# The first and the last expert's gate and up weights loaded before the router has chosen, in a one-core hybrid trunk layer

**Profiler page.** How to read it: one execution, slowest core, us unless ns; L and a number is a source line. 1 busy time by engine, 2 the same in 40 slices (tenths; PEclk the granted TensorE clock), 3 DMA queues, 4 the chain that set the end, 5 groups by cost and what they waited for, 6 DMA issues and landing times.

```text
span 1158.4 us, 15405 instructions
## 1 busy us (share of the span) xinstructions
PE 995.8 (86%) x6060; PEld 506.9 (44%) x6060; DVE 451.9 (39%) x801; ACT 215.5 (19%) x410; POOL 124.4 (11%) x138
## 2 busy tenths in 40 slices
PE   4797999999999988899888999942699999999910
PEld 1585345555555444655456444421233333333300
DVE  5553110510104199958676222245022212222137
ACT  5300100011002320565464111110001000010011
POOL 1001000000000011200100122211000000000046
PEclk9898999999999999789899999975899999999965
DMA  9727740100101000007100010017977657647566
GB/s 386 275 81 221 190 145 8 55 30 27 54 1 55 0 2 3 2 1 301 63 1 1 10 45 36 37 55 285 377 282 298 241 194 300 235 173 306 211 222 249
DMA packets 47071, 158.11 MB, mean 136 GB/s; under 512 B 3178, under 2 KB 27770, under 8 KB 41507
## 3 DMA queue, kind: packets, MB, share of 16 engines
q1 hardware_dynamic: 32864, 98.09, 22.6%
q10 hardware_dynamic: 6628, 33.24, 7.5%
q0 software_dynamic: 7520, 25.95, 6.9%
HBM read 227.26 MB, written 21.23 MB: 215 GB/s over the span
## 4 chain that ended last, share of the span: by engine, by line
PE 80%; DVE 10%; DMA 3%; issue 3%; POOL 2%; ACT 2%; ACTq 0%; SPq 0%; DVEq 0%; POOLq 0%
PE psum L1404 17%; PE psum L1782 14%; PE psum L1701 10%; PE psum L1769 7%; PE psum L1400 7%; PE psum L1398 3%; PE psum L1616 2%; PE psum L1645 2%; PE psum L1757 2%; DMA region_d<-in_gate_up 2%; POOL region_a L521 2%; PE psum L1366 1%; PE psum L1658 1%; PE psum L1620 1%; ACT region_d L672 1%
## 5 line engine op out<-in xcount | busy, mean ns | idle before, releaser
L1404 PE MATMUL psum<-region_b,region_c 128*128 128x512 f32 x480 | 210.5, 597 | 0.0
L1404 PEld LDWEIGHTS psum<-region_b,region_c 128*128 128x128 f32 x480 | 90.7, 191 | 111.1 <-issue 110.4
L1782 PE MATMUL psum<-region_d,region_c 128*64 128x512 f32 x384 | 87.5, 609 | 8.8 <-DMA region_d<-in_gate_up 8.8
L1782 PE MATMUL psum<-region_a,region_c 128*64 128x512 f32 x384 | 86.8, 605 | 0.9 <-ACT region_c L740 0.9
L1701 PE MATMUL psum<-region_c,region_d 128*128 128x512 f32 x192 | 86.9, 596 | 0.0
L1400 PE MATMUL psum<-region_c,region_b 128*128 128x384 f32 (+1 forms) x256 | 83.6, 489 | 0.0
L1278 DVE TENSOR_TENSOR region_d<-region_d,psum 128x256 f32<-128x256 f32 x24 | 10.1, 421 | 164.4 <-ACT region_d L750 164.4
L1400 PEld LDWEIGHTS psum<-region_c,region_b 128*128 128x128 f32 x256 | 48.5, 190 | 34.2 <-issue 0.2
L1272 DVE TENSOR_TENSOR region_c<-psum,region_e 128x1024 f32<-128x1024 f32 x24 | 29.4, 1224 | 71.4 <-PE psum L1769 71.4
L750 ACT ACTIVATE region_d<-psum 128x256 f32<-128x256 f32 x24 | 9.2, 383 | 253.5 <-PE psum L1782 253.5
L1701 PEld LDWEIGHTS psum<-region_c,region_d 128*128 128x128 f32 x192 | 35.9, 190 | 43.7 <-issue 43.5
(11 more groups left out here) (339 smaller groups left out, 1254.5 us busy)
## 6 DMA issues: line engine op xcount, KB each, us to landing
region_a<-in_gate_up SPq DMA_DIRECT2D x24, 2048.0 KB
region_d<-in_gate_up SPq DMA_DIRECT2D x24, 2048.0 KB
region_a<-in_down ACTq DMA_DIRECT2D x24, 1024.0 KB
region_d<-in_down ACTq DMA_DIRECT2D x24, 1024.0 KB
region_d<-in_ada_w SPq DMA_DIRECT2D x16, 1024.0 KB, 7.1
y_d<-region_c ACTq DMA_DIRECT2D x24, 512.0 KB, 3.0
region_c<-in_w_in SPq DMA_DIRECT2D x6, 1536.0 KB, 7.2
region_d<-in_x SPq DMA_DIRECT2D x4, 1024.0 KB, 10.3
```

What stands on the lines that cost most here:

```text
L1404: mm = pe.matmul(bank(u % WIN_BANKS), ring[:, k, m * P:(m + 1) * P], hT[:, k, 512 * h:512 * h + 512], start=(k == 0), stop=(k == KD - 1))
L1782: mm = pe.matmul(bank(j % 2)[SUB * c:SUB * c + SUB], rowT[j % 2][:, k, SUB * c:SUB * c + SUB], wgu[2 * (j % 2) + c][:, k], start=(k == 0), ...
```

**Starting point.**

| what | before |
|---|---|
| median of 3 runs (lowest to highest) | 1157.66 us (1148.7 to 1159.64) |
| the profiled execution's own time | 1160.24 us |
| its span in the trace | 1158.4 us |
| TensorE busy | 995.8 us (86%) |
| VectorE busy | 451.9 us (39%) |
| ScalarE busy | 215.5 us (19%) |
| mean granted TensorE clock | 0.936 |
| gate and up weights | 48 issues of 2048 KB |

**Task.**

```python
mix = jnp.concatenate([o_fox, o_s5, o_hgrn], axis=-1) @ w_out[layer]
x = x + g_m * mix
h = rms_norm(x, norm_ffn_w[layer]) * (1 + sc_f) + sh_f
x = x + g_f * moe_ffn(h, router_w, router_b, moe_w_gate[layer], moe_w_up[layer], moe_w_down[layer])
...
# moe_ffn: best group of four experts, then the two best inside it
for e in range(N_EXPERTS):
    hid = jax.nn.silu(t @ w_gate[e]) * (t @ w_up[e])
    y = y + combine[:, e:e + 1] * (hid @ w_down[e]).astype(F32)
```

**Modification.** Lane 0 now takes the last 12 pieces in reverse order, and lanes 1 to 3 take pieces 0 to 11, 12 to 23 and 24 to 35. Tile 0 so begins with the last piece (expert 15) and the first piece (expert 0). The gate and up weights of these two experts are loaded by name after the attention's last block, during the output projection. When the pieces are known, VectorE compares the two guesses with the chosen experts, and tile 0's own loads become conditional. Tile 1's loads no longer wait for tile 0's rows. The buffers are laid out anew so that the two early loads overwrite nothing in use, and the slot numbers of the rows get four more vector operations.

```diff
-        wgu = [cut(r_, o, KD, 2 * FF) for r_, o in ((ra, 0), (ra, 6144), (rd, 0), (rd, 6144))]
-        wdn = [cut(r_, o, 2, D) for r_, o in ((ra, 4096), (ra, 10240), (rd, 4096), (rd, 10240))]
+        wgu = [cut(r_, o, KD, 2 * FF) for r_, o in ((ra, 6144), (rd, 6144), (ra, 0), (rd, 0))]
+        wdn = [cut(r_, o, 2, D) for r_, o in ((ra, 10240), (rd, 10240), (ra, 4096), (rd, 4096))]
...
             sp.dma_start(x2, A["x"][0].rearrange("(i p) d -> p i d", p=P)).then_inc(sem("x2_in"), 16)
+            sp.wait_ge(sem("f_pv"), len(pairs))
+            sp.wait_ge(sem("fox_ss"), 2)
+            for c, e in ((0, NE - 1), (1, 0)):
+                sp.dma_start(wgu[c], A["gate_up"][e]).then_inc(sem("guessed_in"), 16)
...
             def load(t, j, r):
                 e = [sp.value_load(load_e[0:1, bass.ds(2 * t + c, 1)], min_val=0, max_val=NE - 1) for c in range(2)]
-                first = isinstance(t, int) and t < 2
+                first = isinstance(t, int) and t == 1
                 new = [None if first else sp.value_load(load_new[0:1, bass.ds(2 * t + c, 1)], min_val=0, max_val=1) for c in range(2)]
-                if isinstance(t, int) and t == 1:
-                    sp.wait_ge(sem("row_in0"), 16)
-                    sp.wait_ge(sem("weights_set"), 2)
+                if isinstance(t, int) and t == 0:
+                    sp.wait_ge(sem("guessed_in"), 32)
...
             act.wait_ge(step("expert_ready"), nth("expert_ready"))
-            act.wait_ge(sem("gu_in0"), 16)
-            act.wait_ge(sem("gu_in1"), 16)
+            act.wait_ge(sem("gu_in2"), 16)
+            act.wait_ge(sem("gu_in3"), 16)
             load_down(0, 0)
             act.wait_ge(sem("weights_set"), 2)
             take_rows(0, 0)
...
-            link(dve.tensor_tensor(til, b3(cst[:, C_J:C_J + SUBS], NE), end_.unsqueeze(1).to_broadcast([P, SUBS, NE]), ALU.is_ge))
+            link(dve.tensor_tensor(til, b3(cst[:, C_SUB:C_SUB + SUBS], NE), end_.unsqueeze(1).to_broadcast([P, SUBS, NE]), ALU.is_ge))
...
+            for c, e in ((0, NE - 1), (1, 0)):
+                last = dve.tensor_scalar(lanes(sub_new)[:, c, 0:1], lanes(sub_e)[:, c, 0:1], float(e), None, ALU.not_equal)
+            link(last)
...
-            link(dve.scalar_tensor_tensor(out=slots, in0=whole, scalar=float(3 * SUB), in1=slots, op0=ALU.mult, op1=ALU.add))
+            back = tot_[:, 0:2 * NT]
+            link(dve.scalar_tensor_tensor(out=rest, in0=whole, scalar=-float(SUB), in1=slots, op0=ALU.mult, op1=ALU.add))
+            link(dve.tensor_scalar(back, whole, -2.0, float(SUBS - 1 - RUN), ALU.mult, ALU.add))
+            link(dve.scalar_tensor_tensor(out=back, in0=whole, scalar=float(3 * RUN), in1=back, op0=ALU.is_ge, op1=ALU.mult))
+            link(dve.scalar_tensor_tensor(out=whole, in0=whole, scalar=float(RUN), in1=back, op0=ALU.add, op1=ALU.add))
+            link(dve.scalar_tensor_tensor(out=slots, in0=whole, scalar=float(4 * SUB), in1=rest, op0=ALU.mult, op1=ALU.add))
```

More of the change, by code:

```diff
@@ L114 @@
 C_EPS = C_HEADS + P
-C_F = C_EPS + 1
+C_SUB = C_EPS + 1
+C_F = C_SUB + SUBS
 S5_PAR = 3 * S5_M + S5_G + 4 * S5_M * S5_C
@@ L133, in shape_constants @@
     c[:, C_EPS] = EPS
+    c[:, C_SUB:C_SUB + SUBS] = np.r_[np.arange(SUBS - 1, 3 * RUN - 1, -1), np.arange(3 * RUN)]
     m = np.zeros((P, len(NARROW), BLK // 2), np.int32)
@@ L302, in hybrid_trunk_layer @@
         h2T = [cut(ra, 4096 + D * i, KD, P) for i in range(2)]
-        sq2 = cut(ra, 8192, D)
+        sq2 = cut(re_, 5168, D)
         parts = [cut(ra, 10240 + P * i, P) for i in range(2)]
@@ L306, in hybrid_trunk_layer @@
         branch = [cFox[:, 0], cFox[:, 1], cFox[:, 2], cS5[:, 0], cS5[:, 1], cHg[:, 0], cHg[:, 1], cHg[:, 2]]
[L308 to L312, removed]
+        rt = [r_[:, o + P * i:o + P * (i + 1)] for r_, o in ((re_, 2304), (rd, 14464)) for i in range(6)]
+        rs_ = [rd[:, 12288 + 32 * i:12288 + 32 * (i + 1)] for i in range(12)]
+        thr = cut(rc, 6144, NE, T // SUB)
+        til = cut(rc, 6656, SUBS, NE)
+        sub_e, sub_new = cut(rc, 7936, SUBS), cut(rc, 8016, SUBS)
         slot_a, slot_b = little(NT, I32), little(NT, I32)
@@ L316, in hybrid_trunk_layer @@
         load_e, load_new = [re_[:, o:o + SUBS].bitcast(I32) for o in (6192, 6192 + SUBS)]
-        place = rd[:, 0:NT * P].bitcast(BF16).rearrange("p (n s) -> p n s", s=P)
-        tile_is = cut(rd, 1024, 2 * NT, 32)
-        number = rd[:, 1536:2048].bitcast(BF16).rearrange("p (part n s) -> p part n s", part=2, s=32)
-        wgu = [cut(r_, o, KD, 2 * FF) for r_, o in ((ra, 0), (ra, 6144), (rd, 0), (rd, 6144))]
-        wdn = [cut(r_, o, 2, D) for r_, o in ((ra, 4096), (ra, 10240), (rd, 4096), (rd, 10240))]
+        place = rc[:, 0:NT * P].bitcast(BF16).rearrange("p (n s) -> p n s", s=P)
+        tile_is = cut(rc, 1024, 2 * NT, 32)
+        number = rc[:, 1536:2048].bitcast(BF16).rearrange("p (part n s) -> p part n s", part=2, s=32)
+        wgu = [cut(r_, o, KD, 2 * FF) for r_, o in ((ra, 6144), (rd, 6144), (ra, 0), (rd, 0))]
+        wdn = [cut(r_, o, 2, D) for r_, o in ((ra, 10240), (rd, 10240), (ra, 4096), (rd, 4096))]
         rows = [cut(rc, D * i, D) for i in range(4)]
@@ L723, in _ @@
                 act.wait_ge(sem("x2_ready"), i + 1)
+                if i == 0:
+                    act.wait_ge(step("a2_ready"), nth("a2_ready"))
                 act.activation(sq2, x2[:, i], ACT.Square, accum_out=ssq2[:, i:i + 1]).then_inc(sem("ssq2"), 1)
```

**Outcome.** New time over old: 0.9962, so close to no change.

The changed kernel takes 1152.0 us (median of 20 runs, 1146.88 to 1157.61); before, 1157.74 us in the same comparison (1148.7 to 1161.73). The ratio is 0.9962, with a 95% interval of 0.9947 to 0.9978 (the two medians alone give 0.9950, which lies inside it). The profiled execution of the changed kernel has a span of 1149.6 us.

The account below looks back on a forecast made before the run. Weight loads were taken to bound the kernel between the choice of experts and tile 1. Tile 1's earlier start (3.1 us) plus its shorter run (2.5) save about 5.6 us: 1152 us expected, between 1145 and 1157.

Parts of the forecast that it names:

- the mechanism as a whole: Between choice of experts and tile 1: with tile 0's 4.2 MB out, tile 1's weights come first and tile 1 follows without pause.
- the sum: Tile 1 starting at about 822.2 instead of 825.33 gives 3.1 us, its shorter run 2.5: about 5.6 us saved.
- the bytes taken out: Between choice of experts and tile 1: tile 0's 4.2 MB leave the stretch, so tile 1's weights come first.
- The early loads are free: In the output projection, which TensorE bounds: the two early loads should cost no time.
- Both guesses hold: At tile 0: first and last piece belong to experts 0 and 15, so its two loads are skipped.
- what holds tile 0: Before tile 0: ScalarE waits for tile 1's weights, free near 810.8 instead of 805.52; tile 0 starts some 5.3 us later.
- half of their 2.1 MB: During tile 1's weight loads: half the row gathers' 2.1 MB moves among them at 400 GB/s; weights in at about 808.
- the added vector operations: Before the row gathers: at 0.2 us each they delay the gathers by about 1 us, hidden behind ScalarE's wait.
- The clock's share: At tile 1: with no pause before it, it takes about 7.02 us, as tile 2, and not 9.56.
- a slow outcome: Gathers and reads hold weights until about 814; tile 0 starts near 817.5, tile 1 misses its gain: about 1160 us.

**Why the prediction was right, and where two of its steps missed.**

The time came as forecast (1152.0 us; the ratio is 0.9962, from 0.9947 to 0.9978), and so did the mechanism as a whole: TensorE no longer waits for tile 1's weights. Two steps on the way missed, and 1.9 us of loss stood in no term of the sum; these errors partly cancel, and it is partly luck that the time was met so closely.

**The main cause.** The 4.2 MB of tile 0's gate and up weights leave the stretch between the choice of experts and tile 1, and tile 1's own loads start at once and no longer stand behind tile 0's rows. Before, tile 1's loads were issued only when tile 0's rows were in, and TensorE then waited 8.79 us for them; after, they are issued 5.06 us after the choice is known (790.98 less 785.92), and the wait is gone. In the traces both parts are needed. From the end of the output projection to the end of tile 1's first matmuls, the kernel took 77.80 us with both undone, 75.47 with only the wait removed, 76.88 with only the early loads, and 71.13 with both: 2.33 and 0.92 us less, and 6.67 together. With the wait removed alone, 8.4 MB of weights are on the way when the rows are fetched, and these land 12.01 us after their gather; with the early loads alone, tile 1's weights start late and TensorE waits 6.1 us for them. These are single traces, in which two kernels of nearly the same course differ by some 0.5 us (77.28 before, 77.80 with both parts undone), so the 0.92 is hardly clear of that. The times point the same way, but their intervals overlap: the ratio to the kernel before is 0.9991 (0.9966 to 1.0017) with only the wait removed, 0.9980 (0.9957 to 1.0003) with only the early loads, 0.9962 with both. The prediction gave its reason as the bytes taken out; the earlier issue was in its sum, but that neither part is worth much alone was not said.

The other part of the change, the turned lane with its padding first, is not the cause: with it in place and early loads and the wait's removal undone the kernel took 1159.29 us (ratio 1.0016, from 0.9992 to 1.0040).

**The early loads are free, as forecast.** From 650 to 660 us the DMA engines are 0.99 busy with them, TensorE 10.00 of 10 us, and the output projection takes as long as before. Both guesses hold: tile 0's loads show as skipped, 0.10 us of issue where a real one takes 0.35.

**The wrong step: what holds tile 0.** The prediction put tile 0's start 5.3 us later, because ScalarE waits for tile 1's weights, then issues two down loads, then copies the rows. Measured from the moment the choice is known, tile 0 starts 2.68 us later (21.71 us, before 19.03), and it is not ScalarE that ends the wait. ScalarE was through with the down loads' issue 20.65 us after the choice (806.57 less 785.92), where the forecast had about 23.5 (810.8 less 787.33). Of that difference 0.6 us is an earlier issue of tile 1's weights (5.06 us after the choice, where the forecast had 5.7). Most of the rest is that the gathers took less from the weights than half of their 2.1 MB: when the 4.2 MB of weights were across, at about 803.2, the gathers had moved 0.27 MB. These are the packets, MB and share of the two DMA queues from 790 to 803.2, q1 with the weights and q0 with the gathers:

```profile
q1 hardware_dynamic: 280, 4.19, 79.9%
q0 software_dynamic: 67, 0.27, 5.0%
```

The rows were turned at 806.71, 0.14 us after ScalarE was free. With ScalarE's copy put ahead of its wait, tile 0 started no earlier (21.93 us) and the kernel took 1153.0 us. What sets the start is the gather of tile 0's rows. It is issued 0.83 us later than before, and takes 8.04 us from its issue where it took 6.18; the two make up the 2.68. The chain's line for it before:

```profile
797.23 6.18 DMA region_c<-h_d,small
```

After the change tile 1's weights move beside it. With no weights on the way (early loads, and tile 1's held back until the rows are in) the same gather took 4.66 us, and with twice as many (the wait removed alone) 12.01. Where weights are on the way throughout, the gather's first packet is seen only 4.0 to 4.5 us after its issue (0 of its packets from 796.65 to 800.65), and 1.5 to 2.0 us after it where there are none; why it starts later stays open. From then on it shares: these are the same two queues from 801.65 to 802.65, with 20 packets each, but with four times as many bytes of weights as of rows:

```profile
q1 hardware_dynamic: 20, 0.33, 76.4%
q0 software_dynamic: 20, 0.08, 19.9%
```

The Trainium skill (DMA: Bandwidth & Descriptors, "Queues, rings and completion order") says that each DMA engine goes round the queues that have work, a packet at a time; the trace agrees, with these 20 packets of each queue. So once it has begun, the rows' short transfer doesn't stand behind the whole of the long one.

**The second wrong step: the added vector operations.** They were said to hide behind ScalarE's wait. Since the rows set the start, they don't: the gather is issued 10.73 us after the choice is known, and before it was 9.90. The 0.8 us is on the chain.

**What was not in the sum.** From the output projection's end to `expert_ready`, the moment the choice is known, the changed kernel took 30.84 us and the one before 29.72. Two added vector operations make 0.25 of that (30.60 with them left out); the rest is in the last router matmuls, which ran at the lower clock level in this trace (granted clock 0.50 from 765 to 775) and at 0.67 on average in that of before. All runs with the new layout show 0.50 there, against one trace of the kernel before: whether the layout or chance does it stays open. Tile 0's matmuls took 9.63 us and not 8.81, for they ran longer at 1.2 GHz before the clock rose (granted clock 0.72 from 810 to 815, before 1.00).

**The clock's share, as forecast.** Tile 1 took 7.09 us where it had taken 9.56: without the pause ahead of it the granted clock stays at 1.00, where before it was 0.51 from 820 to 825, with TensorE idle, and tile 1 began at that. That stretch before, and then after (busy time by engine, clock, DMA, GB/s):

```profile
820.00:825.00 5.00, 0.00 (x0) 0.00 (x0) 0.00 (x0) 0.00 (x0) 0.00 (x0) 0.51 1.00 420
...
820.00:825.00 5.00, 5.00 (x26) 2.06 (x24) 0.00 (x0) 0.00 (x0) 0.00 (x0) 1.00 0.37 120
```

The Trainium skill (TensorE: Matmul & The Clock Gate, Part 1) says that the clock gate halves an idle TensorE's clock and that it comes back with work; the trace agrees, with 2.47 us for one tile.

**The sum as it came.** Choice known 1.12 later, tile 0's start 2.68 later, tile 0 0.82 longer, the gap to tile 1 8.30 shorter (1.86 for 10.16), tile 1 2.47 shorter: 6.15 us less in the stretch, where 5.6 were forecast. Tile 0's start was forecast 2.6 us too late, and the 1.12 and 0.82 were not in the sum: here the errors cancel. The 6.15 us are 0.53% of the time, at the edge of the interval of the ratio (0.22 to 0.53%); the rest of the kernel after tile 1 is as before, since TensorE works through tile after tile without a wait.

The prediction also named a slow outcome, 1160 us if tile 1's weights were in only at about 814. Its sum doesn't hold: it lets tile 1 miss the clock's gain, though tile 1 would follow tile 0 without a pause there too, and with the gain kept the same terms give about 1158. The weights were in at about 803.2, and the case didn't arise.

**What to carry to other kernels.**

A load that is known ahead (or can be guessed and mended by a condition) is worth moving into a stretch that TensorE bounds, but read what comes behind it: here 3.42 of the 6.67 us in the stretch came only with both parts, the bytes moved and the removal of a wait that kept the next loads back (2.33 and 0.92 us for either alone). When bulk loads are pulled forward, look at which short transfer on the critical path now shares the DMA engines with them: the rows' gather took over as the last to arrive. An engine that issues loads and also computes passes each wait on to its own work: with the early loads in place and tile 1's loads held back for the rows, the stretch took 76.88 us where ScalarE waited for tile 0's loads alone, and 80.26, 2.98 more than before the change, where it copied the rows first and then waited for tile 1's loads ahead of tile 0's activation.

**What the runs showed of the hardware beyond what I expected.**

The gather of one tile's rows (0.5 MB) has no fixed price here; it goes by what moves beside it: 4.66 us from the issue with no weights on the way, 5.34 just behind the down loads, 6.18 at the end of a 4.2 MB load (before), 8.04 in the midst of one (after), 12.01 with 8.4 MB on the way. Beside the weights it moves about one packet for each of theirs, but at a quarter of the bytes (20 packets each in 1 us, 0.08 and 0.33 MB). And skipped loads are cheap (0.08 and 0.10 us of issue) but their reads are not: six register reads and two skipped issues put the first real issue 5.06 us after the choice was known, where two reads alone had put it 1.57 us after.
